# The D term of a Mamba-2 group: fp32 matmuls with a diagonal, or a product on VectorE and a sum on GpSimd

**Profiler page.** How to read it: one execution, slowest core, us unless ns; L and a number is a source line. 1 busy time by engine, 2 the same in 40 slices (tenths; PEclk the granted TensorE clock), 3 DMA queues, 4 the chain that set the end, 5 groups by cost and what they waited for, 6 DMA issues and landing times.

```text
span 3185.1 us, 55620 instructions; the slowest of 8 cores (3165.1 to 3185.1 us)
## 1 busy us (share of the span) xinstructions
PE 2631.7 (83%) x15072; PEld 1360.5 (43%) x15072; DVE 2030.5 (64%) x4034; ACT 1622.7 (51%) x3396; POOL 1410.9 (44%) x2676
## 2 busy tenths in 40 slices
PE   1688877778886899999999777776888769999999
PEld 1344444434444444444444344443455434444444
DVE  0246676667673459887752676765777535887874
ACT  1346667655563245544421676774665613544441
POOL 4223333246756456666221322223665635755521
PEclk9797899889897899999999899997999879999999
DMA  7536665222213546444442000002222153643442
GB/s 149 113 43 78 73 78 67 38 37 41 31 27 62 157 138 220 153 153 153 146 120 54 15 15 8 8 1 41 38 34 38 23 163 120 220 138 133 140 141 84
DMA packets 82396, 277.54 MB, mean 87 GB/s; under 512 B 9704, under 2 KB 18024, under 8 KB 79600
## 3 DMA queue, kind: packets, MB, share of 16 engines
q0 software_dynamic: 57312, 185.16, 28.2%
q1 hardware_dynamic: 24784, 88.82, 8.2%
HBM read 320.66 MB, written 50.87 MB: 117 GB/s over the span
## 4 chain that ended last, share of the span: by engine, by line
PE 50%; DVE 15%; ACT 13%; issue 12%; POOL 4%; DMA 3%; POOLq 1%; DVEq 1%; ACTq 0%; SPq 0%; another core or an unknown queue 0%
PE ps L115 48%; DVE xT L136 2%; PE ps L118 2%; DVE ag L136 2%; ACT PT L121 2%; ACT lnv L121 2%; DMA rowd<-bgate 2%; DMA rowd<-x 1%; ACT rs L121 1%; ACT junk L121 1%; DVE rowb L124 1%; DVE ytok L136 1%; DVE qf L140 1%; DVE bcf L136 1%; DVE av L136 1%
## 5 line engine op out<-in xcount | busy, mean ns | idle before, releaser
L115 PE MATMUL ps<-hT,wup 128*128 128x512 bf16 x2816 | 625.2, 380 | 15.9 <-DVE ag L136 14.9
L115 PEld LDWEIGHTS ps<-hT,wup 128*128 128x128 bf16 x2816 | 273.5, 98 | 357.0 <-issue 38.0
L121 ACT ACTIVATE PT<-ps 128x512 bf16<-128x512 f32 (+3 forms) x640 | 307.4, 525 | 157.3 <-PE ps L115 155.3
L115 PE MATMUL ps<-wdn,actT 128*128 128x512 bf16 x1408 | 312.0, 379 | 0.3 <-DVE actT L124 0.3
L124 POOL TENSOR_TENSOR sq<-qf 128x512 bf16<-128x512 f32 x128 | 135.4, 1057 | 376.2 <-DVE qf L140 376.2
L136 DVE SCALAR_TENSOR_TENSOR ag<-ps,pfm_sb,ag 128x511 f32<-128x511 f32 x352 | 263.5, 749 | 40.3 <-ACT ag L121 7.2
L136 DVE SCALAR_TENSOR_TENSOR av<-ps,pfm_sb,av 128x511 f32<-128x511 f32 x352 | 263.4, 748 | 32.1
L124 POOL TENSOR_TENSOR rowa<-rowa,rowb 128x512 f32<-128x512 f32 x128 | 162.2, 1268 | 260.5 <-DVE rowb L124 258.5
L115 PE MATMUL ps<-hT,wqk 128*128 128x512 bf16 x1024 | 265.4, 407 | 5.3 <-ACT lnv L121 3.2
L115 PE MATMUL ps<-qT,kT 128*128 128x512 bf16 (+3 forms) x640 | 212.5, 375 | 41.3 <-DVE qf L140 14.3
L121 ACT ACTIVATE ag<-ag 128x512 f32<-128x512 f32 x176 | 110.9, 630 | 251.8 <-DVE ag L136 251.8
(11 more groups left out here) (191 smaller groups left out, 5237.5 us busy)
## 6 DMA issues: line engine op xcount, KB each, us to landing
wup<-w_up_bf POOLq DMA_DIRECT2D x176, 512.0 KB, 4.4
wx<-w_xbc POOLq DMA_DIRECT2D x96, 256.0 KB, 4.1
rowd<-x SPq DMA_DIRECT2D x32, 512.0 KB, 3.7
rowa<-x SPq DMA_DIRECT2D x32, 512.0 KB, 3.7
x_scr<-rowa SPq DMA_DIRECT2D x32, 512.0 KB, 2.6
rowa<-x_scr SPq DMA_DIRECT2D x32, 512.0 KB, 4.9
y<-rowa SPq DMA_DIRECT2D x32, 512.0 KB, 2.7
w_up_bf<-w_up POOLq DMA_DIRECT2D x22, 512.0 KB, 17.9
```

Of the source, the lines that this page charges most:

```text
L115: return NO_INST if self.h is None else self.h.matmul(out, lhsT=lhsT, rhs=rhs, start=start, stop=stop)
L121: return NO_INST if self.h is None else self.h.activation(out=out, in_=in_, func=func, **kw)
```

**Starting point.**

| what | before |
| --- | --- |
| time, median of 3 | 3185.84 us |
| the profiled execution: its time; span of core 1 in it | 3186.61 us; 3185.1 us |
| TensorE busy | 2631.7 us (83%) |
| VectorE busy | 2030.5 us (64%) |
| ScalarE busy | 1622.7 us (51%) |
| GpSimd busy | 1410.9 us (44%) |
| chain that ended last: TensorE, VectorE, ScalarE, "issue", GpSimd | 50%, 15%, 13%, 12%, 4% |

**Computes.**

```python
xbc = jax.nn.silu(causal_dwconv(xbc, conv_ssm_w, conv_ssm_b))
xs, bm, cm = jnp.split(xbc, [...], axis=-1)          # xs: (16, 2048, 16 heads, 64)
dt = jax.nn.softplus((dt + dt_bias).astype(jnp.float32))
a = -jnp.exp(a_log.astype(jnp.float32))
y = ssd_chunked(xs * dt[..., None], dt * a, bm, cm)  # y_diag + y_off
y = y + xs * d_skip.astype(jnp.float32)[:, None]     # the D term
y = y.reshape(bsz, seq, D_SSM) * jax.nn.silu(z.astype(jnp.float32))
y_ssm = rms_norm(y, ssm_norm_g)                      # over each half of 512
```

**Modification.** The diagonal and its matmuls are gone; "y" holds only `MT` x `xdt`. A third multiply on VectorE makes `xd`, x times d_skip, out of the bank "xtr", and waits for the gate of the chunk before to have read `xd`. GpSimd adds `t1` to `xd` and multiplies the sum with silu(z). VectorE's `t1` and ScalarE's `xT` are released by earlier events than before.

```diff
@@ -401,13 +401,12 @@
     nsel = base.put("nsel", [128, 16, 128], BF16)
     neg4 = base.put("neg4", [128, 4, 128], BF16)
-    diagd = base.put("diagd", [128, 8, 128])
     gssm = base.put("gssm", [128, 1024])
     halfT = base.put("halfT", [128, 1])
     pfm = base.put("pfm_sb", [128, NPF])
-    pbc = base.put("pbc_sb", [128, 32])
+    pbc = base.put("pbc_sb", [128, 48])
     a_bc = base.put("a_bc", [128, 16])
@@ -519,6 +518,7 @@
     sz = sh.ring("sz", 2, [128, 512])
     t1 = sh.ring("t1", 2, [128, 512])
+    xd = sh.ring("xd", 2, [128, 512])
     yg = sh.ring("yg", 2, [128, 512])
@@ -557,6 +557,7 @@
     cv_acc, cv_mac, cv_sil, corr_part, corr_set = (sig(n) for n in ("cv_acc", "cv_mac", "cv_sil", "corr_part", "corr_set"))
     part_set, mt_set, hinb_set, hdec_set = (sig(n) for n in ("part_set", "mt_set", "hinb_set", "hdec_set"))
+    d_sum = sig("d_sum")
     gate_set, sq_set, rst_set, yn_part, yn_set = (sig(n) for n in ("gate_set", "sq_set", "rst_set", "yn_part", "yn_set"))
@@ -784,12 +785,8 @@
                 e.wait_ge(*mt_set.at(b, c, gi))
                 e.wait_ge(*PS.of("xtr", b, c, gi).out)
-                for i in range(4):
-                    j = gi * 4 + i
-                    e.mm(u.t[:, i * 128:(i + 1) * 128], xT[(g * 8 + j) % XS][:, t0:t0 + 128], diagd[:, j, :], True, False)
-                    for h in (2 * i, 2 * i + 1):
-                        k = e.mm(u.t[:, h * 64:(h + 1) * 64], MT[gi][:, h, :], xdt[gi][:, h * 64:(h + 1) * 64], False,
-                                 h == 2 * i + 1)
+                for h in range(8):
+                    k = e.mm(u.t[:, h * 64:(h + 1) * 64], MT[gi][:, h, :], xdt[gi][:, h * 64:(h + 1) * 64], True, True)
                 k.then_inc(*u.filled)
@@ -961,7 +958,7 @@
                     m = g * 8 + cc - XS
                     if m >= 0:
-                        e.wait_ge(*PS.of("y", b, m // 8 * 4 + 3, m % 8 // 4).full)
+                        e.wait_ge(*PS.of("xtr", b, m // 8 * 4 + 3, m % 8 // 4).full)
                     a = xT[(g * 8 + cc) % XS]
@@ -1304,14 +1301,18 @@
                      dt_tok[:, c, gi * 8:gi * 8 + 8].unsqueeze(2).to_broadcast([128, 8, 64]), ALU.mult)
                 e.tt(xdtt[gi][:].rearrange("p (h d) -> p h d", d=64), pv,
-                     dtx[:, c, gi * 8:gi * 8 + 8].unsqueeze(2).to_broadcast([128, 8, 64]), ALU.mult).then_inc(*u.drained)
+                     dtx[:, c, gi * 8:gi * 8 + 8].unsqueeze(2).to_broadcast([128, 8, 64]), ALU.mult)
+                if c:
+                    e.wait_ge(*gate_set.at(b, c - 1, gi))
+                e.tt(xd[gi][:].rearrange("p (h d) -> p h d", d=64), pv,
+                     pbc[:, 32 + gi * 8:40 + gi * 8].unsqueeze(2).to_broadcast([128, 8, 64]), ALU.mult).then_inc(*u.drained)
             elif kind == "y":
                     u = PS.of("yoff", b, c, gi)
                     e.wait_ge(*u.full)
-                    e.wait_ge(*gate_set.at(b, c - 1, gi))
+                    e.wait_ge(*d_sum.at(b, c - 1, gi))
                     e.tt(t1[gi][:].rearrange("p (h d) -> p h d", d=64), u.t[:].rearrange("p (h d) -> p h d", d=64),
@@ -1409,11 +1410,7 @@
             e.tt(sel[:], sel[:], selp[p - 1][:], ALU.add).then_inc(*consts.tick("sel+", p))
             e.wait_ge(*consts.at("sel+", p))
-        e.ts(nsel[:], sel[:], -1.0, None, ALU.mult).then_inc(*consts.tick("nsel"))
-        e.wait_ge(*d_const[0].at())
-        for j in range(8):
-            i = e.ts(diagd[:, j, :], ident_f[:], pf("dskip", j), None, ALU.mult)
-        i.then_inc(*consts.tick("all"))
+        e.ts(nsel[:], sel[:], -1.0, None, ALU.mult).then_inc(*consts.tick("all"))
@@ -1539,7 +1536,10 @@
                     e.wait_ge(*yn_set.at(b, c - 1, gi))
                     e.wait_ge(*sq_set.at(b, c - 1, gi))
-                e.tt(yg[gi][:], t1[gi][:], sz[gi][:], ALU.mult).then_inc(*gate_set.tick(b, c, gi))
+                e.wait_ge(*PS.of("xtr", b, c, gi).out)
+                e.tt(xd[gi][:], t1[gi][:], xd[gi][:], ALU.add).then_inc(*d_sum.tick(b, c, gi))
+                e.wait_ge(*d_sum.at(b, c, gi))
+                e.tt(yg[gi][:], xd[gi][:], sz[gi][:], ALU.mult).then_inc(*gate_set.tick(b, c, gi))
             elif kind == "yn":
@@ -1834,7 +1834,8 @@
     sh["bgate"] = f(np.stack([np.asarray(inp["b_ada"])[0][m * 1024:(m + 1) * 1024] for m in (2, 5)]))
     sh["pbc"] = f(np.concatenate([np.broadcast_to(np.asarray(inp["dt_bias"])[0][None, :], (128, 16)),
-                                  np.broadcast_to(np.asarray(inp["a_log"])[0][None, :], (128, 16))], axis=1))
+                                  np.broadcast_to(np.asarray(inp["a_log"])[0][None, :], (128, 16)),
+                                  np.broadcast_to(np.asarray(inp["d_skip"])[0][None, :], (128, 16))], axis=1))
     wk = w_in.reshape(8, 128, 5648)
```

More of the change, by code:

```diff
@@ L361, in build @@
     bgate_d = dram("bgate", [2, 1024])
-    pbc_d = dram("pbc", [128, 32])
+    pbc_d = dram("pbc", [128, 48])
     wqk_d = dram("w_qk", [8, 128, 8, 2, 128])
```

**Estimate beforehand.** No engine alone was taken to bound the SSD loop, but a chain of waits through TensorE, ScalarE and VectorE, on GpSimd in chunks 12 to 15. 0 us plus +20 less about 6 gave +14: 3200 us, between 3171 and 3222.

**Outcome.** Change in run time: +0.89%.

The changed kernel takes 3214.87 us (median) against 3185.49 us for the kernel before on the same chip: the ratio is 1.0089, 95% interval [1.0069, 1.0108], 29 us slower. The forecast was 3200 us, range 3171 to 3222. Disturbed executions are left out of every comparison; where that left only one or two of an experiment, it has no ratio and is judged by its trace.

The account below looks back on a forecast made before the run.

Parts of the forecast that it names:

- Chunks 12 to 15: +20 us less 6: SSD loop, chunks 12 to 15: GpSimd's added 2.6 us a chunk count whole, +20 us, less about 6 where other stalls shrink.
- VectorE's products: +1.4 us a chunk on the chain: SSD loop: two added VectorE multiplies of 0.685 us a chunk, among the convolutions that release z's bank, lengthen the chain.
- I take 0 us: SSD loop, chunks 0 to 11: TensorE's saving against VectorE's +1.4 us and GpSimd's delay, taken as 0 us a sequence.
- TensorE's saving: Diagonal matmuls removed: about 0.6 us a half, 1.2 us a chunk, roughly double at the lower clock; 1.2 to 2.5 us.
- partly hides: Half 0 of each chunk: TensorE's saving there partly hides behind VectorE's own work; no separate size given.
- GpSimd's delay in the short chunks: Chunks 0 to 11: GpSimd, busy 125.27 of 186 us and nearly full in short chunks, delays the gate; no size given.
- The wait for the gate: Chunks 0 to 11: xd waits for GpSimd's gate, which the nearly full GpSimd delays; no size given.

**Why the prediction was right, and which of its terms were not.**

The prediction said slower, 3200 us, with 3214.87 measured: the side and the range held. The rise was 29 us where its sum had 14, and the number stayed inside the range because the range was wide: one of its terms, that of chunks 0 to 11, failed. The main cause, as the runs show it: removing the diagonal matmuls is worth 23.7 us in the two SSD loops (623.1 us before, medians of the cores), but VectorE's extra multiply costs 34.0 us and GpSimd's extra sum 35.5 us when each is added alone, 61.9 us together, because between TensorE's turns the loop is held by VectorE, and in chunks 12 to 15 and the short rounds of chunks 1 to 7 by GpSimd. Net, the loops grew by 38.2 us and the slowest core by 29 us.

**Chunks 12 to 15: +20 us less 6, measured +12.5.** The prediction read them as GpSimd's own round, 40.00 us busy of 52, and charged two sums of about 1.3 us a chunk in full. GpSimd's round, from one decay of the state to the next, grew from 12.07 to 14.57 us, and with the sum alone this stretch was 17.8 us longer than with neither addition; the diagonal's removal alone shortened it by 5.5 us. Right. The Trainium skill, in the table "Engine selection" of "GPSIMD Engine Reference", gives an elementwise operation of two inputs as about 2x slower on GpSimd than on VectorE; the trace agrees, 1266 ns for the sum of 128x512 fp32 against 687 ns for VectorE's add of the same shape, which reads one of its inputs from PSUM.

**VectorE's products: +1.4 us a chunk on the chain.** The prediction priced them at 0.685 us each, about 33 us in 24 chunks. With the product alone, chunks 1 to 11 of both sequences were 32.5 us longer than with neither, and from chunk 12 on 1.5 us. Right, in place and nearly in size: they stand among the convolutions whose end releases the bank of z. A part of the 32.5 us may be the clock, granted at 0.85 with the product and 0.88 with neither.

**"I take 0 us" for chunks 0 to 11: measured +23.9 us.** This is the step that failed, in two of its terms. First, TensorE's saving was set at 1.2 to 2.5 us a chunk, 29 to 60 us in 24 chunks, and is 20.0 us there. On the engine more than foreseen is saved. The prediction took 0.21 us of every 0.36 us for the two bf16 products, which is how long the records of their weight loads last, and left 0.15 us for the diagonal. The starts of the matmuls, 843.40, 843.70 and 843.76 us, give 0.30 us of the 0.36 to the two fp32 matmuls and 0.06 us to the two bf16 ones, so the diagonal was 1.2 us a half and not 0.6; a block of y fell from 1.44 to 0.29 us. In the changed kernel the eight products start every 28 to 30 ns at a granted clock of 1.0, the level of 2.4 GHz, and mostly every 53 or 54 ns at 0.5, that of 1.2 GHz. The Trainium skill ("TensorE: Matmul & The Clock Gate", "Back-to-back issue gap") puts the floor between the starts of small matmuls at about 25 ns, and the trace agrees: 28 ns is just above it. But nearly all that counts lies in half 1's block. With the diagonal gone from half 1 alone the loops were 20.0 us shorter, with it gone from half 0 alone 7.8 us longer, and there TensorE stood 23.0 us in front of a PSUM bank that VectorE was draining. The prediction had said that half 0's saving "partly hides"; it should have counted next to none: with half 1's diagonal already gone, half 0's gave 3.7 us more (603.1 to 599.4 us, while the clock fell from 0.92 to 0.88). Second, GpSimd's delay in the short chunks was named and given no price. With the sum alone chunks 1 to 11 were 17.7 us longer than with neither, 14.1 of them up to the eighth copy of the state. There GpSimd's short rounds grew from between 18.9 and 20.5 us to between 20.9 and 22.1 us, without a wait for another engine in front of the state's decay. VectorE's additions of the convolution's corrections, 128x3 each, also became slower with the sum, 35.2 us in the two loops against 23.4; how the 17.7 us divide between the two was not shown.

**The wait for the gate.** The prediction mentioned that GpSimd would delay the gate for which `xd` waits. The waits came, up to 4.77 us each and 17.4 us on the slowest core, but four `xd` tiles in place of two gave back 7.1 us of the 38.2. It is a minor part; the work of the two engines is the cause.

**The clock.** TensorE's granted clock fell from 0.91 to 0.88 in chunks 0 to 7 and from 0.86 to 0.79 in 12 to 15, where it idled more, and the projection's matmuls went from 394 to 431 ns in the mean. The kernel without the diagonal and without either addition has 425 ns there and still the shortest loops of all. On core 0 the two kernels had nearly the same clock, 0.89 and 0.87 in the two loops of the changed one and 0.88 and 0.89 in those of the other, and the loops took 657.2 against 599.4 us: 57.8 of the 61.9 us stand at an equal clock. So the clock does not make the loss. It takes something off the gain: in the kernel before, the second loop took 307.6 us on a core with 0.93 and 313.0 us on one with 0.91. By this, as an estimate, the fall to 0.89 and 0.88 could by itself account for the 7.8 us by which the loops grew without half 0's diagonal; no run isolated that share.

**What to carry to other kernels.**

Work that leaves the busiest engine is worth only what lies between that engine's wait and its next hand-over: ask for each block separately whether the engine, arriving earlier, finds its buffer free. Take the length of a piece of that work from the starts of the matmuls, not from the lengths of records that overlap. When the work lands on two engines that take turns with it, price both, by their in-order rounds in the shortest iterations, not by their mean load (64% and 44% here). And a visible wait on a buffer is worth removing only where the engine waited for is not itself full.

**What the runs showed of the hardware that was not expected.**

The starts of 64-column bf16 matmuls, each with its own weight load, were 28 to 30 ns apart at a granted clock of 1.0 and mostly 53 or 54 ns apart at 0.5, though the record of each load lasts 95 ns or more. Between two fp32 matmuls it was the same: 0.06 us for the two.

The page's two groups lose 150.8 us of busy time (119.0 of the diagonal, and the y products go from 63.0 to 31.2), but TensorE's busy time fell by 58.6 us only (core 1 before, core 7 after). Most of the difference is overlap: the records of the two groups lie over each other and together covered 123.5 us, and 31.2 us after. The rest is that other matmuls ran longer, those of the SSD projection alone 213.5 us against 189.4.

VectorE's operations that read PSUM kept their time (676 to 693 ns for a product of 128x512 fp32), but where both inputs come from SBUF the time of one operation varied: 692 to 1605 ns for a product of 128x512 fp32 outside the loops, and 0.15 to 1.22 us for the addition of a 128x3 correction. No run here shows what decides between the two ends.
